# FF1's second part: another order of a quad's products, later sums of W_ff2, and their return issued by GpSimd

## The diff under test

In a quad, quarters 2 and 3 (their first products) now come before the second product of quarter 0; the waits of ScalarE and VectorE on the count of finished quarters follow. The loads and stores for the W_ff2 sums start at quad 14 (W2AT) in place of quad 0. The return of the sums, before issued by SyncE between its stores of hq, is issued by GpSimd between its loads of W22 and W11.

```diff
--- before.py
+++ after.py
@@ -26,6 +26,7 @@
 TE = 7
 NPE = 8
 LATE = 7
+W2AT = 14
 W1AT = {0: (0, 1), 1: (2, 3), 2: (4, 5), 3: (6, 7)}
 SLOTS = {0: (), 1: (1,), 2: (1, 5), 3: (1, 3, 6), 4: (1, 3, 5, 7), 5: (2, 3, 4, 5, 7), 6: (0, 1, 2, 4, 6, 7),
          7: (1, 2, 3, 4, 5, 6, 7), 8: (0, 1, 2, 3, 4, 5, 6, 7)}
@@ -646,10 +647,10 @@
             if i >= 2:
                 e.wait_ge(ud_d, 5 * (i - 2) + 5)
             quarter(i, 1, s2, t2)
+            quarter(i, 2, a21, b12)
+            quarter(i, 3, s1, t1)
             e.wait_ge(y1_a, i + 1)
             quarter(i, 0, a12, b21, onto=True)
-            quarter(i, 2, a21, b12)
-            quarter(i, 3, s1, t1)
             e.wait_ge(ud_d, 5 * i + 2)
             quarter(i, 2, a22, t4, onto=True)
             e.wait_ge(ud_d, 5 * i + 3)
@@ -888,7 +889,7 @@
                     e.wait_ge(rq_a, 3 * (i - 1) + n)
                     e.activation(out=h_quad(i - 1, k, tk), in_=buf.rearrange("p (s t) -> p s t", s=2),
                                  func=AF.Square).then_inc(hq_a, 1)
-            e.wait_ge(p_mm, 7 * i + 3)
+            e.wait_ge(p_mm, 7 * i + 5)
             if i:
                 e.wait_ge(hq_a, 3 * i)
             e.activation(out=r11, in_=bank(b), func=AF.Relu).then_inc(rq_a, 1)
@@ -1266,12 +1267,12 @@
             if i >= 2:
                 e.wait_ge(hq_a, 3 * (i - 1))
             add(1, 1, y1t, u2)
-            e.wait_ge(p_mm, 7 * i + 4)
+            e.wait_ge(p_mm, 7 * i + 3)
             e.wait_ge(ud_d, 5 * i + 1)
             if i >= 1:
                 e.wait_ge(hq_d, i)
             add(2, 2, u2, u3)
-            e.wait_ge(p_mm, 7 * i + 5)
+            e.wait_ge(p_mm, 7 * i + 4)
             e.wait_ge(ud_d, 5 * i + 2)
             add(3, 3, u3, u3)
             e.wait_ge(p_mm, 7 * i + 6)
@@ -1461,15 +1462,22 @@
                                 (W11p22, q11, q22, ALU.add), (W21p22, q21, q22, ALU.add), (W11p12, q11, q12, ALU.add)):
                 e.tensor_tensor(out=o[:, w - 2], in0=a, in1=b, op=op).then_inc(w2_pool, 1)
 
-        for kc in range(16):
-            if kc % 2 == 0:
-                e.wait_ge(p_mm, 7 * (16 * (NG - 1) + kc + 2))
-            e.dma_start(out=w2s(kc, W22), in_=w_ff2[kc // 4 + 4][:, (kc % 4) * 1024 + 512:(kc % 4 + 1) * 1024]
-                        ).then_inc(w2r_in, 16)
-            if kc % 2:
-                for k in (kc - 1, kc):
-                    e.dma_start(out=w2s(k, W11), in_=w_ff2[k // 4][:, (k % 4) * 1024:(k % 4) * 1024 + 512]
-                                ).then_inc(w2q_in, 16)
+
+        for k in range(2):
+            e.wait_ge(w2x_out[k], 16 * 16)
+        for q in range(8):
+            e.wait_ge(p_mm, 7 * (16 * (NG - 1) + 2 * q + 2))
+            for kc in (2 * q, 2 * q + 1):
+                e.dma_start(out=w2s(kc, W22), in_=w_ff2[kc // 4 + 4][:, (kc % 4) * 1024 + 512:(kc % 4 + 1) * 1024]
+                            ).then_inc(w2r_in, 16)
+            a = q // 7
+            e.dma_start(out=flat2(w1q[q])[:, (4 + 2 * a) * 512:8 * 512],
+                        in_=w2x[q, :, a:2].rearrange("p w k c -> p (w k c)")).then_inc(w2m_in if a else w2s_in[q // 2], 16)
+            e.dma_start(out=ext[q].rearrange("p a b c d -> p (a b c d)"),
+                        in_=w2x[q, :, 2:5].rearrange("p w k c -> p (w k c)")).then_inc(w2e_in, 16)
+            for kc in (2 * q, 2 * q + 1):
+                e.dma_start(out=w2s(kc, W11), in_=w_ff2[kc // 4][:, (kc % 4) * 1024:(kc % 4) * 1024 + 512]
+                            ).then_inc(w2q_in, 16)
 
         for i in range(NI):
             for s in range(2):
@@ -1577,15 +1585,6 @@
             e.wait_ge(w2_pool, 5 * (n + 1))
             e.dma_start(out=w2x[kc // 2][:, :, kc % 2, hf * 256:(hf + 1) * 256], in_=w2o[n % 2]
                         ).then_inc(w2x_out[n % 2], 16)
-
-        def w2_take(q):
-
-            e.wait_ge(p_mm, 7 * (16 * (NG - 1) + 2 * q + 2))
-            a = q // 7
-            e.dma_start(out=flat2(w1q[q])[:, (4 + 2 * a) * 512:8 * 512],
-                        in_=w2x[q, :, a:2].rearrange("p w k c -> p (w k c)")).then_inc(w2m_in if a else w2s_in[q // 2], 16)
-            e.dma_start(out=ext[q].rearrange("p a b c d -> p (a b c d)"),
-                        in_=w2x[q, :, 2:5].rearrange("p w k c -> p (w k c)")).then_inc(w2e_in, 16)
 
         def mix_turn(m):
             for k in range(2):
@@ -1645,12 +1644,14 @@
             g, p = divmod(i, 16)
             if i == 0:
                 finish_mix()
+            n = i - W2AT
+            if n == 0:
                 w2_load(0)
                 w2_load(1)
-            elif i <= 32:
-                w2_store(i - 1)
-                if i < 31:
-                    w2_load(i + 1)
+            elif 1 <= n <= 32:
+                w2_store(n - 1)
+                if n < 31:
+                    w2_load(n + 1)
             if p < 8 and g + 1 < NG:
                 if p == 0 and g:
                     e.wait_ge(p_mm, 7 * 16 * g)
@@ -1664,14 +1665,11 @@
                         e.dma_start(out=flat2(hT[0][z]), in_=hsc[0, :, z * 4096:(z + 1) * 4096]).then_inc(hT_in[z], 16)
                     e.dma_start(out=x1r[0], in_=x1s[0:256, :].rearrange("(s p) d -> p s d", p=128)).then_inc(x1r_in[0], 16)
                     e.dma_start(out=flat2(w2l), in_=w2x[7, :, 0].rearrange("p k c -> p (k c)")).then_inc(w2l_in, 16)
-                if p >= 2 and p % 2 == 0:
-                    w2_take(p // 2 - 1)
             e.wait_ge(hq_a, 3 * (i + 1))
             e.wait_ge(hq_d, i + 1)
             G = G0 + g
             e.dma_start(out=hsc[4 * G:4 * G + 4, :, p * 512:(p + 1) * 512].rearrange("s p n -> p s n"),
                         in_=hq[i % 3].rearrange("p s k t -> p s (k t)")).then_inc(hq_out[i % 3], 16)
-        w2_take(7)
         for z in range(2):
             e.dma_start(out=flat2(hT[1][z]), in_=hsc[1, :, z * 4096:(z + 1) * 4096]).then_inc(hT_in[2 + z], 16)
         for k in range(3):
```

## The program it belongs to

```
# per layer; x is (8, 8192, 1024) float32, one layer
q, k, v, gu, gv = split(x @ w_in)
attn = banded_window_attention(q, k, v, sink)          # 8 heads, |t - s| <= 128
sgu  = gelu(gu) * (w_spatial LN(gelu(gv)) + b_spatial) # chunks of 128 positions
mix  = concat(rms_norm(attn), rms_norm(sgu)) @ w_out
x    = layer_norm(ALPHA * x + mix)
h    = square(relu(x @ w_ff1))                         # 1024 -> 4096
x    = layer_norm(ALPHA * x + h @ w_ff2)               # 4096 -> 1024
```

## Where the time went without the edit

| | |
|---|---|
| median of 3 runs | 2578.19 us (2574.26 to 2583.73) |
| the profiled execution's own time | 2574.61 us |
| its span, slowest core | 2573.0 us |
| spans of the eight cores | 2558.9 to 2573.0 us |
| PE, DVE, ACT, POOL busy | 94%, 72%, 45%, 35% |
| matmuls of the quads (L620), busy | 453.9 us, x1792, first at 1335.2, last at 1783.4 us |
| PE idle before L620, released by DVE's additions | 29.8 us, 64 times |

### Profiler output for the unedited kernel

The page is one execution under the profiler, slowest core; times in us unless marked ns, Lnnn a source line. Parts: engine busy times, 40 slices in busy tenths (PEclk is TensorE's granted clock), DMA queues, the critical chain, the costliest instruction groups (busy, mean ns, idle before and its releaser), DMA issues.

```text
span 2573.0 us, 49577 instructions; the slowest of 8 cores (2558.9 to 2573.0 us)
## 1 busy us (share of the span) xinstructions
PE 2429.1 (94%) x15020; PEld 1180.0 (46%) x15020; DVE 1855.8 (72%) x3151; ACT 1162.6 (45%) x2067; POOL 910.0 (35%) x1123
## 2 busy tenths in 40 slices
PE   3679999999999999999998899988999999999998
PEld 2445555555555555555543333333444444444443
DVE  3667788888888888888878766655656666656656
ACT  3556666666666666666645566654001001001000
POOL 1422222222222222222225453011455555555554
PEclk7789999999999999999999999999999999999999
DMA  9964454545545564564459696298454454454452
GB/s 262 149 126 119 129 135 125 143 120 131 135 122 142 127 135 126 130 132 127 122 153 224 172 224 173 83 232 214 168 197 164 163 197 164 164 196 164 164 196 99
DMA packets 314980, 401.98 MB, mean 156 GB/s; under 512 B 141408, under 2 KB 247904, under 8 KB 305632
## 3 DMA queue, kind: packets, MB, share of 16 engines
q1 hardware_dynamic: 270112, 258.54, 34.7%
q0 software_dynamic: 27792, 46.41, 12.3%
q10 hardware_dynamic: 16816, 93.85, 10.2%
HBM read 235.42 MB, written 161.48 MB: 154 GB/s over the span
## 4 chain that ended last, share of the span: by engine, by line
PE 84%; DVE 6%; issue 5%; DMA 2%; ACT 1%; POOL 1%; SPq 1%; DVEq 0%; POOLq 0%; ACTq 0%
PE psum L667 30%; PE psum L555 15%; PE psum L620 11%; PE psum L538 8%; PE psum L421 4%; PE psum L463 4%; PE psum L451 4%; PE psum L476 2%; PE psum L486 2%; DVE u L1261 2%; PE psum L438 1%; PE psum L436 1%; DMA wsf<-ws_s 1%; PE psum L499 1%; DMA hsc<-hq 1%
## 5 line engine op out<-in xcount | busy, mean ns | idle before, releaser
L555 PE MATMUL psum<-x1T,w1q 128*128 128x512 bf16 x2048 | 482.7, 381 | 0.0
L1381 POOL TENSOR_SCALAR stats<-stats 128x1 f32<-128x1 f32 x320 | 102.3, 320 | 1046.3 <-ACT sgu_n L797 365.6
L667 PE MATMUL psum<-w1q,hT 128*128 128x512 bf16 x1984 | 445.7, 380 | 5.6 <-DMA w1q<-w2x 3.5
L919 ACT ACTIVATE x1r<-x1r,stats 128x1024 f32<-128x1024 f32 x62 | 77.1, 1243 | 684.9 <-DVE stats L1322 677.4
L749 ACT ACTIVATE pT<-sS 128x512 bf16<-128x512 f32 x380 | 236.1, 623 | 241.3 <-DVE sS L949 241.0
L667 PE MATMUL psum<-ext,hT 128*128 128x512 bf16 x1536 | 342.0, 379 | 0.0
L1307 DVE SCALAR_TENSOR_TENSOR x1r<-psum,x1r 128x512 f32<-128x512 f32 x320 | 208.6, 685 | 154.7 <-PE psum L667 153.1
L667 PEld LDWEIGHTS psum<-w1q,hT 128*128 128x128 bf16 x1984 | 194.4, 98 | 241.4 <-issue 8.8
L949 DVE SCALAR_TENSOR_TENSOR sS<-psum,biasT 128x512 f32<-128x512 f32 x380 | 253.8, 683 | 69.3 <-PE psum L476 35.2
L620 PE MATMUL psum<-xS,w1q 128*128 128x512 bf16 x1024 | 254.5, 381 | 37.7 <-DVE u L1261 29.8
L555 PEld LDWEIGHTS psum<-x1T,w1q 128*128 128x128 bf16 x2048 | 184.9, 98 | 214.5 <-issue 27.9
(11 more groups left out here) (121 smaller groups left out, 3340.6 us busy)
## 6 DMA issues: line engine op xcount, KB each, us to landing
hT<-hsc ACTq DMA_DIRECT2D x60, 1024.0 KB, 7.9
ybuf<-x SPq DMA_DIRECT2D x64, 512.0 KB, 4.9
x1s<-ybuf SPq DMA_DIRECT2D x64, 512.0 KB, 2.7
hsc<-hst SPq DMA_DIRECT2D x128, 256.0 KB, 2.5
hsc<-hq SPq DMA_DIRECT2D x64, 512.0 KB, 5.1
out<-x1r SPq DMA_DIRECT2D x31, 1024.0 KB, 4.0
x1r<-x1s ACTq DMA_DIRECT2D x29, 1024.0 KB, 6.3
xT<-xt POOLq DMA_DIRECT2D x64, 256.0 KB, 5.1
```

The source lines that it names most:

```text
L555: ins = e.matmul(psH[u % 2], lhsT=w1q[fc // 4][:, c, (fc % 4) * 128:(fc % 4 + 1) * 128], rhs=x1T[j % 2][:, c, :], start=(c == 0), stop=(c ...
L667: ins = e.matmul(ps, lhsT=lhs[:, kc, :], rhs=w2s(kc, w), start=(kc == 0 and not onto), stop=(kc == 15), skip_group_check=onto)
```

## Measured

The kernel now needs 0.7% less time.

The changed kernel takes 2559.07 us (median of 4 runs, 2555.93 to 2559.99) against 2576.31 us before in the same comparison: a ratio of 0.993, 95% interval 0.9914 to 0.9947. The profiled execution takes 2555.93 us, span 2554.3 us on core 0. So the kernel is 17 us faster.

What follows compares the result with a forecast made beforehand. TensorE was taken to set the pace in FF1's steady stretch, but not alone, with two waits in each quad. Gains of 17, 11 and 8 us, FF2 untouched, summed to 36 us, so 2542 us, range 2522 to 2562.

Steps and rivals of the forecast that it cites:

- The order's 0.6 us in a quad: FF1's second part, steady stretch: the new order removes TensorE's waits for ScalarE's copy and VectorE's second addition, 0.60 us a quad.
- The first group, 11 us: First 14 quads: with GpSimd's W_ff2 sums moved away, a quad falls from 7.2 to 6.4 us, 11 us in all.
- The middle, 17 us: Middle 32 quads: both TensorE waits go, ScalarE and VectorE follow; 32 x 0.6 = 19 us, of which 17 counted.
- so they follow: Middle quads: ScalarE and VectorE, with about 4.3 and 4.1 us of work in a quad, keep up with TensorE.
- The last group, 8 us: Last 16 quads, DMA nearly full: return on GpSimd's queue frees hq's stores, not the bytes; 8 of 9.6 us counted.
- The named risk: FF2's start: return queues behind GpSimd's weight loads, FF2 waits some 45 us for W_ff2, giving 2587 us; slower 0.04.

## Looking back

### Why the prediction was right in direction and short by half

The forecast was 2542 us, 36 us less, from three terms (11 us in the first 16 quads, 17 in the middle 32, 8 in the last 16); 2559.07 us were measured, 17 less, inside the range of 2522 to 2562, near its upper end.

**The main cause of the outcome.** The new order removes TensorE's two pauses in a quad, and the later W_ff2 sums let the first 16 quads run fast, but the middle 32 quads then meet full DMA engines and, on the cores that set the time, give most of their share back. Putting the old order back into the changed kernel cost 20 us (2569.15 against 2548.90 us on the same chip); loading only a quarter of each W_ff2 piece, with all the sums still made, took the changed kernel to 2539.54 us, 35.7 us under the kernel before on its chip. That this is what had been forecast for the whole is partly luck: the groups gave 13.2, 18.2 and 4.4 us as a mean against the first profile of the kernel before, not 11, 17 and 8.

**The order's 0.6 us in a quad: right.** The forecast took two waits of TensorE, 0.6 us together, out of each quad. A quad was 6.62 us; on core 3, whose transfers kept up, it became 6.04 us with no idle time before any matmul, and its middle groups of 16 quads went from 106.2 to 97.2 and 97.0 us.

**The first group, 11 us: right.** The forecast put the gain down to moving GpSimd's sums away. It was 13.1 us as a mean of the cores and 17.3 from the old slowest core to the new one, since two cores of the kernel before, its slowest among them, had also lost the clock there (6.8 us at the half level); against its six cores at full clock the gain is 11.7 us. The forecast had no clock in this term. It took both parts of the change. The order alone left these cores' time as it was (114.9 us at full clock, on another chip), the later sums alone made it 108.0, both together 103.2. Beside GpSimd's sums VectorE's own instructions are slower (0.89 us for one of hq, 0.68 without), VectorE was busy some 78 of 90 us there with either order, and the order alone gained nothing; that VectorE's loop sets the pace is read from this.

**The middle, 17 us: the step that failed.** It said that ScalarE and VectorE have 4.3 and 4.1 us of work in a quad (the window 1580 to 1620 us before gives 4.1 and 4.0), "so they follow". They have the time, but hq, which they write, comes free only when its store has landed, and the DMA engines were not counted. The middle groups gave 8.4 us as a mean and 1.9 us on the core that set the time. The change moves 14 quads' worth of W_ff2 pieces (512 KB in, 320 KB out) from the first group into the middle and runs each quad in less time: on core 0 SyncE's queue used 101.3% of the engines, hq's 512 KB landed in 8.0 us, and ScalarE and VectorE waited 47.4 and 31.0 us to reuse hq. The rows for this were in the profile of before: a DMA share (the part of the 16 DMA engines' time that transfers take) of 0.97 at 1380 us, with quads of 7.2 us, and 1.11 in a window around 1520 us with quads of 6.6 us:

```profile
1500.00:1540.00 40.00, 38.49 (x170) 15.58 (x168) 25.68 (x38) 25.02 (x43) 20.78 (x29) 1.00 1.11 229
```

Of the first row the forecast read only how busy the engines were.

That the W_ff2 loads on full engines are at fault, and not GpSimd's sums or the queue that hq's stores stand in, was tried three ways. GpSimd's sums cut to a sixteenth left hq's landing at 7.5 us; hq's stores on ScalarE's own queue landed in 9.0 us, and the time of the two groups together stayed (203.1 us as a mean, against 203.9 and 201.4); only smaller loads brought the landing to 3.0 us and the groups to 96.7 to 97.3 us on all cores. The Trainium skill, page "DMA: Bandwidth & Descriptors", section "Queues, rings and completion order", says that each DMA engine takes turns among the queues that have work for it. The 69.2% and 32.4% of the two queues, 101.6% together, agree: a second queue brought no second set of engines.

**The last group, 8 us: the second step that failed.** The forecast counted 8 of the 9.6 us that the order's 0.6 us give in 16 quads, as the return of the W_ff2 sums, moved to GpSimd's queue, would free the stores of hq. The order's part came: with the old order put back, on one chip, this group took 115.1 us as a mean against 107.7. The freeing did not: one store took 24.52 us to land where one had taken 20.73 before, and with the return issued by SyncE again the group took 109.2 us, against 109.4 (at a lower clock, on another chip). From slowest core to slowest core the group gave 1.0 us, 3.6 as a mean. 3.25 MB for FF2's first tile stand ahead of that store, and the engines are full around it (share 0.94 to 1.06) whoever issues the return. With these 3.25 MB issued at four quads in place of one the stall went on one core (62 matmuls in its 20 us became 94) and only in part on another; the kernel's time, 2543 to 2565 us, doesn't settle its size. The stalls also cost the clock: the slowest core stood at the half level for 17.0 us of this group, the slowest core before for 3.4 us. VectorE's sums of hT hold up the middle of the group in either kernel, by 2.4 us of the chain before and 4.5 us after.

**The sum.** Against the forecast's 36 us the profiled execution's 18.7 lack 15.1 in the middle and 7.0 in the last group, have 6.3 more in the first, and 1.5 less from start and FF2. The named risk, that the return would queue behind GpSimd's loads and FF2 start 45 us later, didn't come: TensorE idled 3.3 us for a part of w1q after FF2's first 16 matmuls. The 9.2 us that the forecast took for this wait before were a transfer from issue to landing; TensorE had idled 2.1 and 3.5 us. No term of the sum hung on it.

**What stays open.** Why core 0 got 225 GB/s and core 3 243 GB/s from equally full engines in the same profile, so that one lost nearly all of its middle gain and the other nothing. With the share alike and the rate not, the packets themselves took longer on core 0; what made them do so, the engines or what lies behind them, no run here tells. Nor whether the smaller loads help by their bytes, their packets or the time that SyncE takes to issue them; nor how much of the last group the 3.25 MB cost.

### What to carry to other kernels

When a change takes a pause out of the busiest engine's loop, divide the bytes of one turn by the new, shorter turn and look at the DMA share of that stretch before counting the gain: a share near 1 at the old pace is a warning that the transfers can become the limit at the new one, as they did on six of eight cores here, and another queue didn't help. The time is that of the slowest core, so read the groups of all cores, and their clock: a mean of 25 us gained before FF2 was 17 in the kernel. And two parts of a change may need each other, so price them together and apart.

### What was not expected of the hardware

On one of the chips used, the granted clock fell to 0.81 (1.95 GHz of 2.4, above the half level of 1.2 GHz) in stretches of about 15 us on cores 4 to 7 and about 5 us on cores 0 to 3, mostly while TensorE did not idle, where fast quads ran beside the W_ff2 sums and transfers, and in the last group, beside their return. With a quarter of the loads (a DMA share of 0.67) it fell too; in the first group, without sums and W_ff2 transfers, it did not. With the order alone a group with them took 105.9 us and the next without them 97.6; with the changed kernel's return issued by SyncE core 4 stood at a mean of 0.88 through both middle groups. The mean clock of the cores over the whole kernel, 0.976 to 0.989 in the runs of the kernel before on that chip, was 0.966 to 0.979 in those with that return. In the first profile and on the two other chips these groups ran at 1.00, but for at most 10.2 us at the half level on a core in a group. The pace is the likely reason, since the runs of the kernel before kept their mean clock on that chip; but none of them was traced there, and the old order with late sums was not run there, so that is argued and not shown. The Trainium skill, page "TensorE: Matmul & The Clock Gate", Part 1, lists a third state of 13/16 beside the two and would have kernels with dense matmuls on all cores planned at 1.95 GHz. The record's 0.81 agrees with the state, while the 1.00 of the other chips disagrees with planning for it.

A store of 512 KB landed in 3.0 us with the engines at 68% and in 6.9 to 9.0 us with them at 101%. On the core with 6.9 us no wait for it was listed, so the landing time, read beside the share, showed full engines where idle time showed nothing.

VectorE's instructions grew with GpSimd's sums beside them and not with the transfers: one of 0.68 us took 0.89 us beside the sums, and 0.69 us beside full DMA engines with the sums cut to a sixteenth.
